# Another order of the units in a two-layer diffusion step on eight cores

## The diff under test

The units of the opening and of all six attentions stand in another order, and some move from one attention to the next (("S", K1[0]) goes from the end of the third sample group's attention to the start of the fourth's). Some "idle" values and one "by" differ. In the tail ("F", P1, 3) comes in. What each unit computes is unchanged. A scaled-rows unit ("Y"), and other users of its buffer, now wait for the last two transposes of the rows ahead of them, ("n", 2) and ("n", 3), in place of the last alone. Cut to the opening, the fourth attention, parts of the two after it, the head of the tail, and the wait:

```diff
 PROGRAM = [
-    (None, [("WQ", 0), ("MA", 0, 0, 0), ("MA", 0, 0, 1), ("MT", 0, 0), ("MA", 0, 1, 0), ("S", K0[0]), ("MA", 0, 1, 1), ("S", K0[1]), ("MA", 0, 2, 0),
-        ("XE", K0[0]), ("MA", 0, 2, 1), ("MA", 0, 3, 0), ("Y", K0[0]), ("MT", 0, 1), ("MA", 0, 3, 1), ("MT", 0, 2), ("N", K0[0], 0), ("MT", 0, 3),
-        ("N", K0[0], 1), ("Y", K0[1]), ("N", K0[0], 2), ("N", K0[0], 3), ("KV", K0[0], 0), ("KV", K0[0], 1), ("KX", K0[0]), ("RM", K0[0]),
-        ("N", K0[1], 0), ("N", K0[1], 2), ("N", K0[1], 1), ("N", K0[1], 3), ("XE", K0[1]), ("KX", K0[1]), ("KV", K0[1], 0), ("WF", 0),
-        ("KV", K0[1], 1), ("KT", K0[0]), ("RM", K0[1]), ("KC", K0[0]), ("RL", K0[3]), ("KC", K0[1]), ("Q", S0[0], 0), ("KT", K0[1]), ("RM", S0[0]),
-        ("Q", S0[0], 1), ("QC", S0[0], 0), ("Z", S0[0], 0), ("Z", S0[0], 1), ("QC", S0[0], 1), ("Z", S0[0], 2), ("QT", S0[0], 0), ("Q", S0[0], 2),
-        ("QT", S0[0], 1), ("Z", S0[0], 3), ("Q", S0[0], 3), ("QC", S0[0], 2), ("QC", S0[0], 3), ("S", K0[2]), ("QT", S0[0], 2), ("QT", S0[0], 3),
-        ("S", K0[3])]),
...
+    (None, [("MA", 0, 0, 0), ("WQ", 0), ("S", K0[0]), ("S", K0[1]), ("MA", 0, 0, 1), ("MA", 0, 1, 0), ("MA", 0, 1, 1), ("MA", 0, 2, 0),
+        ("MA", 0, 2, 1), ("MT", 0, 0), ("MT", 0, 1), ("Y", K0[0]), ("MA", 0, 3, 0), ("XE", K0[0]), ("MA", 0, 3, 1), ("N", K0[0], 0), ("MT", 0, 2),
+        ("MT", 0, 3), ("N", K0[0], 2), ("N", K0[0], 1), ("N", K0[0], 3), ("Y", K0[1]), ("KX", K0[0]), ("N", K0[1], 0), ("N", K0[1], 1),
+        ("KV", K0[0], 0), ("N", K0[1], 2), ("N", K0[1], 3), ("RM", K0[1]), ("RM", K0[0]), ("KV", K0[1], 0), ("WF", 0), ("KX", K0[1]), ("XE", K0[1]),
+        ("KV", K0[1], 1), ("KV", K0[0], 1), ("KC", K0[0]), ("KC", K0[1]), ("KT", K0[0]), ("Q", S0[0], 0), ("KT", K0[1]), ("Q", S0[0], 1),
+        ("RM", S0[0]), ("QC", S0[0], 0), ("QC", S0[0], 1), ("Z", S0[0], 0), ("Z", S0[0], 1), ("RL", K0[3]), ("Z", S0[0], 2), ("Q", S0[0], 2),
+        ("QT", S0[0], 0), ("Z", S0[0], 3), ("QT", S0[0], 1), ("Q", S0[0], 3), ("QC", S0[0], 2), ("QC", S0[0], 3), ("S", K0[2]), ("QT", S0[0], 2),
+        ("S", K0[3]), ("QT", S0[0], 3), ("RL", S0[1]), ("Y", K0[2])]),
...
-    (S0[3], [("AT", S0[2], 3), ("Y", K1[0]), ("W1",), ("O", S0[2], 0, 0), ("O", S0[2], 0, 1), ("RL", K1[0]), ("RL", K1[1]), ("N", K1[0], 1),
-        ("N", K1[0], 0), ("O", S0[2], 1, 0), ("Y", K1[1]), ("W3", 1), ("N", K1[0], 2), ("N", K1[0], 3), ("XE", K1[0]), ("O", S0[2], 1, 1),
-        ("KV", K1[0], 0), ("KV", K1[0], 1), ("RM", K1[0]), ("N", K1[1], 0), ("CK", 1), ("KC", K1[0]), ("O", S0[2], 2, 0), ("O", S0[2], 2, 1),
-        ("O", S0[2], 3, 0), ("N", K1[1], 1), ("N", K1[1], 2), ("N", K1[1], 3), ("XE", K1[1]), ("KT", K1[0]), ("O", S0[2], 3, 1), ("KV", K1[1], 0),
-        ("KV", K1[1], 1), ("S", K1[2]), ("Y", K1[2]), ("idle", 8), ("RM", K1[1]), ("N", K1[2], 1), ("KC", K1[1]), ("RL", S1[0]), ("N", K1[2], 0),
-        ("XE", K1[2]), ("RL", K1[2]), ("N", K1[2], 2), ("N", K1[2], 3), ("RM", K1[2]), ("KV", K1[2], 0), ("KV", K1[2], 1), ("KC", K1[2]),
-        ("idle", 12), ("KT", K1[1]), ("Q", S1[0], 0), ("RM", S1[0]), ("QC", S1[0], 0), ("Z", S1[0], 0), ("KT", K1[2]), ("Q", S1[0], 1), ("idle", 8),
-        ("QT", S1[0], 0), ("Z", S1[0], 1), ("idle", 8), ("QC", S1[0], 1), ("MA", 1, 4, 0), ("Q", S1[0], 2), ("idle", 8), ("MA", 1, 4, 1),
-        ("QT", S1[0], 1), ("MA", 1, 5, 0), ("QC", S1[0], 2), ("MT", 1, 4), ("Q", S1[0], 3), ("MA", 1, 5, 1), ("QC", S1[0], 3), ("idle", 2),
...
+    (S0[3], [("S", K1[0]), ("RL", K1[1]), ("AT", S0[2], 3), ("Y", K1[0]), ("W1",), ("O", S0[2], 0, 0), ("O", S0[2], 0, 1), ("N", K1[0], 0),
+        ("RL", K1[0]), ("O", S0[2], 1, 0), ("Y", K1[1]), ("W3", 1), ("N", K1[0], 1), ("N", K1[0], 3), ("XE", K1[0]), ("N", K1[0], 2),
+        ("O", S0[2], 1, 1), ("KV", K1[0], 0), ("KV", K1[0], 1), ("N", K1[1], 0), ("CK", 1), ("RM", K1[0]), ("KC", K1[0]), ("O", S0[2], 2, 0),
+        ("O", S0[2], 2, 1), ("O", S0[2], 3, 0), ("XE", K1[1]), ("N", K1[1], 1), ("N", K1[1], 2), ("RM", K1[1]), ("N", K1[1], 3), ("O", S0[2], 3, 1),
+        ("KT", K1[0]), ("KV", K1[1], 0), ("KV", K1[1], 1), ("RL", S1[0]), ("S", K1[2]), ("Y", K1[2]), ("idle", 8), ("N", K1[2], 1), ("RL", K1[2]),
+        ("RM", K1[2]), ("KC", K1[1]), ("N", K1[2], 0), ("N", K1[2], 2), ("N", K1[2], 3), ("KV", K1[2], 0), ("KV", K1[2], 1), ("KC", K1[2]),
+        ("idle", 12), ("RM", S1[0]), ("KT", K1[1]), ("Q", S1[0], 0), ("XE", K1[2]), ("QC", S1[0], 0), ("Z", S1[0], 0), ("idle", 8), ("Q", S1[0], 1),
+        ("QC", S1[0], 1), ("KT", K1[2]), ("Z", S1[0], 1), ("idle", 8), ("QT", S1[0], 0), ("MA", 1, 4, 0), ("Q", S1[0], 2), ("idle", 8),
+        ("MA", 1, 4, 1), ("QC", S1[0], 2), ("MT", 1, 4), ("MA", 1, 5, 0), ("QT", S1[0], 1), ("QT", S1[0], 2), ("Q", S1[0], 3), ("MA", 1, 5, 1),
...
     (S1[0], [("AT", S0[3], 3), ("Z", S1[0], 3), ("O", S0[3], 0, 0), ("O", S0[3], 0, 1), ("O", S0[3], 1, 0), ("O", S0[3], 1, 1), ("O", S0[3], 2, 0),
-        ("S", K1[3], 0), ("O", S0[3], 2, 1), ("S", K1[3], 1), ("O", S0[3], 3, 0), ("RL", K1[3]), ("S", K1[3], 2), ("O", S0[3], 3, 1), ("idle", 11),
-        ("Y", K1[3]), ("idle", 2), ("S", K1[3], 3), ("XE", K1[3]), ("W2",), ("idle", 9), ("N", K1[3], 0), ("N", K1[3], 1), ("N", K1[3], 2),
-        ("N", K1[3], 3), ("KV", K1[3], 0), ("RM", K1[3]), ("KV", K1[3], 1), ("RL", S1[1]), ("f", S1[0], "zp1"), ("f", S1[0], "zp0"), ("XH", S1[0]),
...
+        ("S", K1[3], 0), ("idle", 2), ("S", K1[3], 1), ("O", S0[3], 2, 1), ("O", S0[3], 3, 0), ("O", S0[3], 3, 1), ("RL", S1[1]), ("S", K1[3], 2),
+        ("idle", 8), ("S", K1[3], 3), ("XE", K1[3]), ("idle", 5), ("Y", K1[3]), ("XH", S1[0]), ("W2",), ("N", K1[3], 0), ("N", K1[3], 1),
+        ("N", K1[3], 2), ("N", K1[3], 3), ("KV", K1[3], 0), ("KV", K1[3], 1), ("f", S1[0], "zp1"), ("idle", 6), ("RM", K1[3]), ("f", S1[0], "zp0"),
...
-    (None, [("OA", S1[1], 2, 0), ("OA", S1[1], 2, 1), ("OA", S1[1], 3, 0), ("AT", S1[1], 3), ("O", S1[1], 0, 0), ("O", S1[1], 0, 1),
+    (None, [("OA", S1[1], 2, 0), ("F", P1, 3), ("OA", S1[1], 2, 1), ("OA", S1[1], 3, 0), ("AT", S1[1], 3), ("O", S1[1], 0, 0), ("O", S1[1], 0, 1),
...
             k, s = R1_ORDER[i - 1]
             if k == "Z":
                 return [("dve_ga", s, 3)]
-            return [("acc", s, "n", 3)] if k == "Y" else [("dve_mix", s, 6), ("dve_mix", s, 7), ("pool_mix", s, 0), ("pool_mix", s, 1)]
+            return [("acc", s, "n", 2), ("acc", s, "n", 3)] if k == "Y" else [("dve_mix", s, 6), ("dve_mix", s, 7), ("pool_mix", s, 0), ("pool_mix", s, 1)]
 
         R2_ORDER = [u for u in uses(("KC", "QC", "f")) if u[0] in ("KC", "QC") or u[2:] == ("u0",)]
 
```

More of the change, by code:

```diff
@@ L271 @@
[L271 to L287, removed]
-        ("f", P0, "c0"), ("f", P0, "h1"), ("f", P0, "c1"), ("PO", P0, 1), ("f", P0, "zc0"), ("f", P0, "b0"), ("PO", P0, 0), ("f", P0, "zc1"),
[L289 to L304, removed]
@@ L305 @@
-    (S0[3], [("AT", S0[2], 3), ("Y", K1[0]), ("W1",), ("O", S0[2], 0, 0), ("O", S0[2], 0, 1), ("RL", K1[0]), ("RL", K1[1]), ("N", K1[0], 1),
-        ("N", K1[0], 0), ("O", S0[2], 1, 0), ("Y", K1[1]), ("W3", 1), ("N", K1[0], 2), ("N", K1[0], 3), ("XE", K1[0]), ("O", S0[2], 1, 1),
-        ("KV", K1[0], 0), ("KV", K1[0], 1), ("RM", K1[0]), ("N", K1[1], 0), ("CK", 1), ("KC", K1[0]), ("O", S0[2], 2, 0), ("O", S0[2], 2, 1),
-        ("O", S0[2], 3, 0), ("N", K1[1], 1), ("N", K1[1], 2), ("N", K1[1], 3), ("XE", K1[1]), ("KT", K1[0]), ("O", S0[2], 3, 1), ("KV", K1[1], 0),
-        ("KV", K1[1], 1), ("S", K1[2]), ("Y", K1[2]), ("idle", 8), ("RM", K1[1]), ("N", K1[2], 1), ("KC", K1[1]), ("RL", S1[0]), ("N", K1[2], 0),
-        ("XE", K1[2]), ("RL", K1[2]), ("N", K1[2], 2), ("N", K1[2], 3), ("RM", K1[2]), ("KV", K1[2], 0), ("KV", K1[2], 1), ("KC", K1[2]),
-        ("idle", 12), ("KT", K1[1]), ("Q", S1[0], 0), ("RM", S1[0]), ("QC", S1[0], 0), ("Z", S1[0], 0), ("KT", K1[2]), ("Q", S1[0], 1), ("idle", 8),
-        ("QT", S1[0], 0), ("Z", S1[0], 1), ("idle", 8), ("QC", S1[0], 1), ("MA", 1, 4, 0), ("Q", S1[0], 2), ("idle", 8), ("MA", 1, 4, 1),
-        ("QT", S1[0], 1), ("MA", 1, 5, 0), ("QC", S1[0], 2), ("MT", 1, 4), ("Q", S1[0], 3), ("MA", 1, 5, 1), ("QC", S1[0], 3), ("idle", 2),
-        ("MT", 1, 5), ("Z", S1[0], 2), ("QT", S1[0], 2), ("QT", S1[0], 3)]),
@@ L315 @@
-    (S1[0], [("AT", S0[3], 3), ("Z", S1[0], 3), ("O", S0[3], 0, 0), ("O", S0[3], 0, 1), ("O", S0[3], 1, 0), ("O", S0[3], 1, 1), ("O", S0[3], 2, 0),
-        ("S", K1[3], 0), ("O", S0[3], 2, 1), ("S", K1[3], 1), ("O", S0[3], 3, 0), ("RL", K1[3]), ("S", K1[3], 2), ("O", S0[3], 3, 1), ("idle", 11),
-        ("Y", K1[3]), ("idle", 2), ("S", K1[3], 3), ("XE", K1[3]), ("W2",), ("idle", 9), ("N", K1[3], 0), ("N", K1[3], 1), ("N", K1[3], 2),
-        ("N", K1[3], 3), ("KV", K1[3], 0), ("RM", K1[3]), ("KV", K1[3], 1), ("RL", S1[1]), ("f", S1[0], "zp1"), ("f", S1[0], "zp0"), ("XH", S1[0]),
-        ("KC", K1[3]), ("f", S1[0], "u1"), ("H", S1[0]), ("KT", K1[3]), ("f", S1[0], "u0"), ("idle", 2), ("f", S1[0], "h0"), ("f", S1[0], "c0"),
```

(40 more changed lines are left out.)

27 lines of the change are left out of this document (added).

## The program it belongs to

```python
def _layer(x, mod, ...):
    shift, scl, gate = jnp.split(mod, 3, axis=-1)
    xn = _rmsnorm(x, norm_g) * (1 + scl) + shift
    proj = xn @ w_in
    q, k, v, z_a, h_c, b_c, c_c, z_c, u_p, z_p = jnp.split(proj, SPLIT_IDX, axis=-1)
    q = _rmsnorm(q.reshape(B, n, N_HEADS, HEAD_DIM), q_g)
    k = _rmsnorm(k.reshape(B, n, N_KV_HEADS, HEAD_DIM), k_g)
    # rotary on q and k of the sample rows, cached keys and values appended
    attn = _attend(q, k_all, v_all) * jax.nn.silu(z_a)
    conv = b_c * _short_conv(c_c * h_c, conv_w, conv_b) * jax.nn.silu(z_c)
    pool = _pool_mix(u_p, pool_w, pool_scale) * jax.nn.silu(z_p)
    out = jnp.concatenate([attn, conv, pool], axis=-1) @ w_out
    return x + gate * out, k, v
```

## The kernel as it stood

| | before |
|---|---|
| median of 3 runs | 1089.29 us |
| profiled execution, slowest core | 1086.4 us |
| spans of the 8 cores | 1076.4 to 1086.4 us |
| PE busy | 877.5 us (81%) |
| ACT busy | 630.8 us (58%) |
| DVE busy | 545.0 us (50%) |
| POOL busy | 351.7 us (32%) |
| granted TensorE clock, mean of the slowest core | 0.927 |

### Its profile

How to read it: one execution, slowest core, us unless ns; L and a number is a source line. 1 busy time by engine, 2 the same in 40 slices (tenths; PEclk the granted TensorE clock), 3 DMA queues, 4 the chain that set the end, 5 groups by cost and what they waited for, 6 DMA issues and landing times.

```text
span 1086.4 us, 20840 instructions; the slowest of 8 cores (1076.4 to 1086.4 us)
## 1 busy us (share of the span) xinstructions
PE 877.5 (81%) x7932; PEld 426.9 (39%) x7932; DVE 545.0 (50%) x964; ACT 630.8 (58%) x792; POOL 351.7 (32%) x407
## 2 busy tenths in 40 slices
...
DMA packets 41298, 74.53 MB, mean 69 GB/s; under 512 B 8880, under 2 KB 17328, under 8 KB 41200
## 3 DMA queue, kind: packets, MB, share of 16 engines
...
## 4 chain that ended last, share of the span: by engine, by line
PE 59%; ACT 12%; DVE 10%; issue 7%; DMA 6%; POOL 4%; SPq 1%; DVEq 0%; POOLq 0%; ACTq 0%
PE pp L794 11%; PE pp L946 10%; PE pp L982 10%; PE pp L860 8%; ACT pt L1173 7%; PE pp L744 5%; PE pp L765 4%; DMA wo<-w_ada 3%; PE pp L703 2%; PE pp L660 2%; DMA qg<-w_ada 2%; PE pp L680 2%; ACT junk L1043 2%; DMA xb<-xs 1%; SPq L1842 1%
## 5 line engine op out<-in xcount | busy, mean ns | idle before, releaser
L1173 ACT ACTIVATE pt<-pp 128x1024 bf16<-128x1024 f32 x448 | 454.5, 1023 | 268.6 <-PE pp L946 251.5
L794 PE MATMUL pp<-xn,wi 128*128 128x512 bf16 x672 | 169.5, 387 | 3.1 <-DVE mixf L1353 1.1
L946 PE MATMUL pp<-qg,kv 64*128 64x512 bf16 x576 | 119.1, 410 | 43.1 <-ACT pt L1173 41.0
L982 PE MATMUL pp<-kv,pt 128*128 128x65 bf16 x2304 | 126.3, 200 | 10.8 <-ACT pt L1173 7.0
L982 PEld LDWEIGHTS pp<-kv,pt 128*128 128x128 bf16 x2304 | 90.7, 100 | 82.1 <-issue 74.6
L1707 POOL TENSOR_TENSOR xb<-R,xb 128x512 f32<-128x512 f32 x60 | 78.2, 1308 | 119.4 <-DVE R L1443 102.7
L946 PEld LDWEIGHTS pp<-qg,kv 64*128 64x128 bf16 x576 | 28.0, 94 | 151.0 <-ACT pt L1173 88.1
L1627 POOL TENSOR_SCALAR ss<-ss 128x8 f32<-128x8 f32 x42 | 9.8, 234 | 226.5 <-DVE ss L1269 226.2
L794 PEld LDWEIGHTS pp<-xn,wi 128*128 128x128 bf16 x672 | 59.2, 99 | 59.4 <-issue 3.7
L1443 DVE TENSOR_TENSOR R<-pp,gbc 128x512 f32<-128x512 f32 x64 | 43.6, 688 | 60.9 <-PE pp L860 55.7
L1634 POOL TENSOR_TENSOR rs<-ss,half 128x8 f32<-128x8 f32 x42 | 70.2, 1672 | 9.3 <-POOL ss L1627 9.1
...
## 6 DMA issues: line engine op xcount, KB each, us to landing
...
```

Source lines behind the costliest of these rows:

```text
L794: mm = first(e.matmul(banks[b], lhsT=wi[:, k, FEATS[name]:FEATS[name] + 128], rhs=xn_of(t)[:, k, :], start=(k == 0), stop=(k == 7)))
L946: mm = e.matmul(banks[st + ab], lhsT=KT[64 * ab:64 * ab + 64, kt * 128:(kt + 1) * 128], rhs=q[64 * ab:64 * ab + 64, j, :], start=True, sto ...
L982: mm = e.matmul(banks[4 + ab][:, 66 * i:66 * i + 65], lhsT=pt[:, idx % NPT, ab * 512 + i * 128:ab * 512 + (i + 1) * 128], rhs=V[:, vt, ab, ...
L1173: e.activation(out=pt[:, idx % NPT, :], in_=pp[:, st * 512:(st + 2) * 512], func=AF.Exp, scale=0.125)._wait_ge(*at("st", a, idx)).then_inc ...
```

## A guess before measuring

It took the opening's path through GpSimd, then ScalarE and TensorE taking turns in the attentions, as the bound. 1089.3 - 2 (opening) - 2.5 (second layer's start) = 1084.8 us; it predicted 1085 us, range 1074 to 1095.

## On the chip

Run time stayed within half a per cent, down by 0.34%.

The changed kernel took 1085.65 us (median of 22 runs), the kernel before 1090.99 us (22 runs). The ratio is 0.9966, with a 95% interval of 0.995 to 0.9982: about 3.7 us faster.

The account below looks back on a forecast made before the run.

Parts of the forecast that it names:

- 1089.3 - 2 - 2.5: Whole kernel: 1089.3 us less 2 for the opening and 2.5 for the second layer's start, giving 1084.8 us.
- 1 to 3 us of the opening reaches the first exponential: Opening: loads issued ahead of GpSimd's roots take up to 3.1 us off the path; 1 to 3 us reaches the first exponential.
- Work moved one item earlier or later is neutral while both stay fed: Six attentions: while ScalarE and TensorE stay fed, shifting work by one item changes nothing; gains only where filler is starved.
- the stretches that looked starved: Stretches from 600, 660 and 720 us: low PE busy time or clock 0.50, together leaving 23.4 us idle.
- 2 to 3 us at the start of the second layer, by moving row sums, loads and scaled rows: Second layer's start: these moves take back a tenth of 23.4 us idle, 2 to 3 us.
- The clock falls to half for one more stretch: Second layer's start: gathered key units starve one more 20 us stretch, losing about 6 us, for 1095 us; slower chance 0.17.
- The tail keeps its 21 matmuls ahead of the last head: Tail: the 21 matmuls ahead of the last head stay as they were; no gain or loss was counted.

## Review

### Why the number was right and most of its steps were not

The main cause of the 3.7 us: the new order removes a few stalls of 1 to 5.5 us each that came from a unit standing too close behind what it waits for, and adds nearly as many. (The lengths of the attentions below are means over the eight cores of one profiled execution each.) The largest removed one is TensorE's wait for the weights of the last modulation piece: 4.94 us before and 0.5 after on the slowest cores, 4.2 and 0.9 as a mean over the eight. With that one unit moved two exponentials later in the kernel before, and nothing else, the fourth attention went from 148.4 to 142.4 us and the kernel took 1084.2 us, ratio 0.9952. In the changed kernel other stalls of the same attention use the gain up (148.2 us). With the unit put back early there, it took 151.3 us, but the kernel's 1086.68 us (ratio 0.9962) showed no loss; 3 us is at the edge of what these times can tell. The second is the new plan of the sixth attention: 164.3 to 160.9 us when it was put alone into the kernel before, 160.4 in the changed one. Against them stands an added stall in the first attention, where TensorE waits 2.9 us for keys whose rotation moved back. With that unit restored, the changed kernel's first attention went from 153.7 to 148.5 us and the kernel took 1077.61 us. With the modulation unit moved and the sixth attention's new plan, and none of the added stalls, the kernel took 1079.64 us, ratio 0.9906, so these two gains add.

- **1085 us, range 1074 to 1095; measured 1085.65.** The sum was 1089.3 - 2 - 2.5, a change of 4.5 us where 3.7 was measured, but neither term had its size and the total came out by luck. The opening gave 0.7 us in place of 2. The start of the second layer, from 600 us to the end of the fourth attention, gave 4.1 in place of 2.5. What the prediction had at nothing did not stay there: the first two attentions grew by 3.3 and 2.3 us, the sixth shrank by 3.8, and these nearly cancel.
- **"1 to 3 us of the opening reaches the first exponential": too large.** From the first key projection to the first exponential it was 54.8 us before and 54.1 after, 0.7 us less; the first exponential itself came at 124.7 and 125.0 us, since that projection started 1.1 us later in the one execution. Two other executions with the new opening had it at 123.8 and 123.4 us, with the same 54 us behind the projection. The prediction saw that GpSimd's product, which the first group's keys need before they are turned, stands behind the root of the second key group. It missed that the first group's root now waits for the second's too: it started at 87.1 us instead of 78.2, so the keys were turned 21.3 us after the first key projection started and not 20.5. The 1.5 us won came after that point, and no run says by which unit.
- **"Work moved one item earlier or later is neutral while both stay fed": this step failed.** Between the stretches that looked starved, one item decides whether a load has landed or a rotation is done. Two exponentials of room took 5.5 us out of one interval; one unit behind instead of ahead of a projection put 5.1 us into three. No term stood for the first, the second and the sixth attention. The Trainium skill, "PSUM — Partial Sum Buffer", section "Engine vs sequencer instructions", calls the queues of the other engines strict FIFO and says that matmuls start in program order. By that rule, a matmul whose operand is late holds everything behind it, and the traces agree: while the load was late TensorE ran nothing for 4.94 us.
- **"2 to 3 us at the start of the second layer, by moving row sums, loads and scaled rows": the place was right in part, the means were not.** Of the three starved stretches, the one from 600 us became 3.7 us shorter and the one from 720 us 5.7, the one from 660 us only 0.3, and between 618 and 658 us 4.8 us were added. The row sums (the squares) took 4.4 us from the third attention and gave 2.6 back to the fourth when moved alone, and the time of that kernel shows no gain (ratio 1.0011). Two intervals where keys wait for normed rows are 3.5 us longer after the change. The late modulation piece, which the prediction did not name, makes up for nearly all that was added.
- **"The clock falls to half for one more stretch": it did not come, but a stall does bring it.** In the fourth attention the clock stood at half for 41.4 us before and 37.5 after, means over the cores. With the modulation unit moved alone, the wait shrank by 3.3 us as a mean over the cores and the attention by 5.9, so this stall seems to cost more than its own length. On core 1, after the 4.94 us wait, the granted clock stood at 0.50, 1.2 of 2.4 GHz, for 12 us; with the unit moved, after a wait of 1.35 us, it was at 1.00 again from the second window of 4 us on. Another core, behind a wait of 4.36 us, had 0.62, 0.81 and 0.77 in the next three windows of 4 us, so the length of the stretch at half clock does not follow from the wait alone. The Trainium skill's page "TensorE: Matmul & The Clock Gate", section "What's actually happening", says that "the default state is throttled, and activity releases the throttle". The return of the clock behind each wait agrees; on core 1 it came only after 12 us in which TensorE was busy for 3.43, 3.43 and 4.00 of each 4 us.
- **"The tail keeps its 21 matmuls ahead of the last head": right.** From the last exponential to the end it took 28.2 us before and after.

Left open: which units lengthen the second attention by 2.3 us (TensorE waits 4.2 us there for the halo that GpSimd copies, 3.0 us before), and why the scaled rows and the keys of the second layer take 3.5 us more. Neither was tried, nor was the wait for two transposes in place of one by itself. The sixth attention's plan was moved only as a whole, so which of its units is worth the 3.4 us is open too.
